# A decoder layer on 8 cores: the first FFN's second pass normalised ahead, and the sums of squares of the mixing norm taken inside the last down projections

## What was changed

- Pass 0 and pass 1 read their normalised inputs from different regions (`H1`, `H2`). Own tokens' x is loaded through two staging tiles `XST`, a chunk at a time, twice: beside blocks 12 to 19 of pass 0 for the squares, beside blocks 23 to 30 for the scalings. The sums of squares of `f1o` follow blocks 13 to 20 on TensorE.
- The squares of `mixp` and `mixo` follow each update of x in the last group of down projections; the sums stand on TensorE behind down projection `c + 2`, and the last two chunks' sums behind the first matmuls of the next stage.
- The scalings of `mixp` are spread over blocks 0 to 3 of pass 1.
- After pass 1 the fills of head 0 run without a norm between them, those of own tokens ordered by half; `K` of each half waits for that half's norm.
- The store of x to HBM (`spill`) is issued in four parts during the last down projections, no longer as one store after `mixo`.

```diff
@@ -114,7 +114,14 @@
     for o in (1, 0):
         out += [('K', hd, comp, o, t) for comp in range(2) for t in range(2)]
         out += [('V', hd, o, pair) for pair in range(4)]
-    return out + [('Q', hd, comp, t) for comp in range(2) for t in range(2)]
+    out += [('Q', hd, comp, t) for comp in range(2) for t in range(2)]
+    if hd > 0:
+        return out
+    for t in range(2):
+        out[8 + 6 * t:14 + 6 * t] = [('K', hd, comp, 0, t) for comp in range(2)] + [('V', hd, 0, 2 * t + k) for k in range(2)] + \
+                                    [('Q', hd, comp, t) for comp in range(2)]
+    return out
 def conv_fills(c):
...
+        H1 = bf(o_R1, 16384).rearrange("p (c t) -> p c t", c=16)
+        H2 = bf(o_R2, 16384).rearrange("p (c t) -> p c t", c=16)
+        HFFN = (H1, H2, H2)
...
+        XST = [fp(m + i * 2048, 1024) for i in range(2)]
...
@@ -293,14 +306,16 @@
         SITES = {
-            'f1p': (X, 16, 2, T, P_FFN1, H, D), 'mixp': (X, 16, 2, T, P_MIX, HP, D),
-            'f1o': (X, 16, 2, T, P_FFN1, H, D), 'mixo': (X, 16, 2, T, P_MIX, H, D),
-            'xa': (None, 16, 2, T, P_XA, H, D), 'mem': (MT, 16, 1, 256, P_MEM, MH, D),
-            'f2': (None, 16, 2, T, P_FFN2, H, D), 'fin': (None, 16, 2, T, P_FIN, None, D),
+            'f1p': (X, 16, 2, T, P_FFN1, H1, D), 'mixp': (X, 16, 2, T, P_MIX, HP, D),
+            'f1o': (None, 16, 2, T, P_FFN1, H2, D), 'mixo': (X, 16, 2, T, P_MIX, H2, D),
+            'xa': (None, 16, 2, T, P_XA, H2, D), 'mem': (MT, 16, 1, 256, P_MEM, MH, D),
+            'f2': (None, 16, 2, T, P_FFN2, H2, D), 'fin': (None, 16, 2, T, P_FIN, None, D),
         }
         def site_in(site, c, sl):
             src = SITES[site][0]
+            if site == 'f1o':
+                return XST[c % 2][:, sl]
             return xin(c, sl) if src is None else src[:, c, sl]
         def site_out(site, c, t, sl):
@@ -324,14 +339,22 @@
                 src, nchunk, ntile, tw = SITES[site][:4]
                 for t in range(ntile):
                     for c in range(nchunk):
-                        if site == 'mixo' and c % 4 == 0:
-                            fill_group(FILLS[4 * t + c // 4])
                         e.wait_ge(*after('sq', site, t, c))
                         e.matmul(PS[bank + t][:, 0:tw], ONES, SQ[c % 4][:, 0:tw], start=c == 0, stop=c == nchunk - 1
                                  ).then_inc(done('stat', site, t, c), 1)
+            def stat(site, c, bank):
+                for t in range(2):
+                    e.wait_ge(*after('sq', site, t, c))
+                    e.matmul(PS[bank + t], ONES, SQ[(2 * c + t) % 4], start=c == 0, stop=c == 15).then_inc(done('stat', site, t, c), 1)
             def ffn(p, site):
                 f = 2 if p == 2 else 1
+                H = HFFN[p]
                 for g in range(NG):
                     nj = len(group(p, g))
                     for j in group(p, g):
@@ -342,29 +365,45 @@
                                     e.wait_ge(*after(evac, p, j - 1, t))
                             order = [(kc, t) for t in range(2) for kc in range(16)] if j == 0 else \
                                     [(kc, t) for kc in range(16) for t in range(2)]
+                            if p == 1 and j == 0 and a == 1:
+                                e.wait_ge(*after('ms', 'mixp', 1))
                             for kc, t in order:
                                 if j == 0 and a == 0 and kc == 0:
                                     e.wait_ge(*after('nrm', site, t, 15))
+                                    if p == 1 and t == 1:
+                                        stat('mixp', 14, 2)
+                                        stat('mixp', 15, 2)
                                 mm = e.matmul(PS[2 * a + t], bv[:, a, kc, :], H[:, kc, tsl(t)], start=kc == 0, stop=kc == 15)
                                 if kc == 15:
                                     mm.then_inc(done(kind, p, j, t), 1)
+                        if p == 0 and 13 <= j <= 20:
+                            if j == 13:
+                                e.wait_ge(*after('xup', 0, 0, 15, 1))
+                            for c in range(2 * (j - 13), 2 * (j - 13) + 2):
+                                stat('f1o', c, 6)
                     for c in range(16):
                         bv = weights(('dn', f, g, c, p))[:, 0:nj * 128].rearrange("p (j m) -> p j m", j=nj)
                         if c == 0:
                             e.wait_ge(*after('actb', p, g * GJ + nj - 1, 1))
-                            if g == 0:
+                            if g == 0 and p != 1:
                                 e.wait_ge(*after('ms', site, 1))
+                        if p == 0 and g == 1 and c == 1:
+                            e.wait_ge(*after('ms', 'f1o', 1))
                         b = 4 + 2 * (c % 2)
                         for t in range(2):
                             if c >= 2:
                                 e.wait_ge(*after('xup', p, g, c - 2, t))
                             elif g > 0:
                                 e.wait_ge(*after('xup', p, g - 1, 14 + c, t))
+                            elif p == 1:
+                                e.wait_ge(*after('xup', 0, 3, 14 + c, t))
                         for jj in range(nj):
                             for t in range(2):
                                 mm = e.matmul(PS[b + t], bv[:, jj, :], ACTB[:, jj, tsl(t)], start=jj == 0, stop=jj == nj - 1)
                                 if jj == nj - 1:
                                     mm.then_inc(done('dn', p, g, c, t), 1)
+                        if p < 2 and g == 3 and c >= 2:
+                            stat(('mixp', 'mixo')[p], c - 2, 2)
             def proj2(kind, key, bv, bank, src, *tag):
@@ -383,6 +422,8 @@
                     e.wait_ge(*after(*evacuated(FILLS[n - 2])))
                 else:
                     e.wait_ge(*after('xup', 1, 3, 15, n))
+                if fill in (('K', 0, 0, 0, 0), ('K', 0, 0, 0, 1)):
+                    e.wait_ge(*after('nrm', 'mixo', fill[4], 15))
                 if kind == 'K':
                     _, hd, comp, o, t = fill
                     bv = weights(('k', hd)).rearrange("p (k m) -> p k m", k=16)
@@ -403,6 +444,8 @@
                     for kc in range(16):
                         mm = e.matmul(bank, bv[:, kc, comp * 128:(comp + 1) * 128], hown(kc, t), start=kc == 0, stop=kc == 15)
                 else:
+                    if fill == ('cC', 0, 0):
+                        e.wait_ge(*after('halo'))
                     mm = conv_group(fill, bank)
                 mm.then_inc(done(*fill), 1)
@@ -501,14 +544,12 @@
             e.wait_ge(M.sem('ldc'), 16)
             stats('f1p')
             ffn(0, 'f1p')
-            stats('mixp')
-            stats('f1o')
             ffn(1, 'f1o')
-            stats('mixo', 4)
-            for fill in head_fills(0)[8:]:
-                if FNUM[fill] == 8:
-                    e.wait_ge(*after('halo'))
+            for n, fill in enumerate(head_fills(0)):
                 fill_group(fill)
+                if n == 0:
+                    stat('mixo', 14, 2)
+                    stat('mixo', 15, 2)
             for hd in range(8):
                 attention(hd)
             finish(7, QORDER[-1], [])
...
@@ -626,14 +667,21 @@
                 src, nchunk, ntile, tw = SITES[site][:4]
                 for t in range(ntile):
                     for c in range(nchunk):
-                        if t == 0 and site in ('f1p', 'f1o') and c % 4 == 0:
-                            e.wait_ge(M.sem(f'ldx{c // 4}'), 16 if site == 'f1p' else 32)
-                        if site == 'mixo' and c % 4 == 0 and 4 * t + c // 4 > 0:
-                            evacuate(FILLS[4 * t + c // 4 - 1])
+                        if t == 0 and site == 'f1p' and c % 4 == 0:
+                            e.wait_ge(M.sem(f'ldx{c // 4}'), 16)
                         square(c % 4, SQ[c % 4][:, 0:tw], site_in(site, c, slice(t * tw, (t + 1) * tw)), 'sq', site, t, c)
                         n_sq[c % 4] = ('stat', site, t, c)
-                    e.wait_ge(*after('ms', site, t))
-                    e.activation(out=RS[t][:, 0:tw], in_=RS[t][:, 0:tw], func=AF.Sqrt).then_inc(done('sqrt', site, t), 1)
+                    root(site, t, tw)
+            def root(site, t, tw=T):
+                e.wait_ge(*after('ms', site, t))
+                e.activation(out=RS[t][:, 0:tw], in_=RS[t][:, 0:tw], func=AF.Sqrt).then_inc(done('sqrt', site, t), 1)
+            def chunk_squares(site, c):
+                for t in range(2):
+                    k = (2 * c + t) % 4
+                    square(k, SQ[k], site_in(site, c, tsl(t)), 'sq', site, t, c)
+                    n_sq[k] = ('stat', site, t, c)
             def ffn(p):
                 for j in range(NJ):
@@ -641,7 +689,20 @@
                         e.wait_ge(*after('gate', p, j, t))
                         if j > 0:
                             e.wait_ge(*after('actb', p, j - 1, t))
```

(118 more changed lines are left out.)

## The program it belongs to

```
x  = x + 0.5 * (silu(rms(x) @ Wgate) * (rms(x) @ Wup)) @ Wdown      # FFN 1, inner width 5504
h  = rms(x); z = h @ W_mix_in        # q | k | v | conv B | conv C | conv x | gates
x  = x + W_mix_out(gated sum of causal differential attention and causal conv)
x  = x + cross_attention(rms(x), rms(mem));  x = x + 0.5 * swiglu2(rms(x));  out = rms(x)

def rms_norm(x, g, eps=1e-6):
    return x * rsqrt(mean(x * x, axis=-1) + eps) * g
```

## Baseline

| | |
|---|---|
| median time (3 runs) | 4921.78 us |
| fastest run | 4919.68 us |
| profiled execution, its own time | 4920.85 us |
| its span (slowest core) | 4919.2 us |
| spans of the 8 cores | 4908.9 to 4919.2 us |
| TensorE busy | 4537.9 us (92%), 22976 matmuls |
| VectorE busy | 1257.4 us (26%) |
| ScalarE busy | 687.3 us (14%) |
| mean busy share of the DMA engines, slice by slice | 10% to 50% |
| bytes read from and written to HBM | 652 MB |

### Its profile

The page is one execution under the profiler, slowest core; times in us unless marked ns, Lnnn a source line. Parts: engine busy times, 40 slices in busy tenths (PEclk is TensorE's granted clock), DMA queues, the critical chain, the costliest instruction groups (busy, mean ns, idle before and its releaser), DMA issues.

```text
span 4919.2 us, 56300 instructions; the slowest of 8 cores (4908.9 to 4919.2 us)
## 1 busy us (share of the span) xinstructions
PE 4537.9 (92%) x22976; PEld 2227.3 (45%) x22976; DVE 1257.4 (26%) x1802; ACT 687.3 (14%) x1246; POOL 263.5 (5%) x490
## 2 busy tenths in 40 slices
PE   3999999949999999899999889999996789999995
PEld 1444444414444444465656555544443234444442
DVE  2021111150201111345444543211113521020213
ACT  2000000030000000234434310000002200000001
POOL 0000000000000000000000000000000000000000
PEclk9999999969999999999999999999998799999997
DMA  5353535343535353511111124444464333443533
GB/s 116 61 91 59 94 57 97 55 100 66 86 60 95 57 97 55 127 34 27 36 37 28 27 52 78 74 77 77 77 141 75 59 60 61 84 79 66 88 56 95
DMA packets 83065, 351.85 MB, mean 72 GB/s; under 512 B 8064, under 2 KB 10368, under 8 KB 62720
## 3 DMA queue, kind: packets, MB, share of 16 engines
q0 software_dynamic: 69984, 303.72, 36.3%
q1 hardware_dynamic: 12832, 44.53, 2.8%
HBM read 635.13 MB, written 16.78 MB: 133 GB/s over the span
## 4 chain that ended last, share of the span: by engine, by line
PE 89%; DVE 5%; issue 2%; DMA 2%; ACT 1%; another core or an unknown queue 0%; DVEq 0%; ACTq 0%; SPq 0%; POOLq 0%
PE ps L348 36%; PE ps L365 18%; PE ps L373 12%; PE ps L390 5%; PE ps L417 5%; PE ps L398 4%; DVE arena L800 3%; PE ps L404 2%; PE ps L414 2%; PE ps L442 1%; PE ps L427 1%; DVE arena L797 1%; DMA arena<-x_oth 1%; PE ps L436 1%; PE ps L605 1%
## 5 line engine op out<-in xcount | busy, mean ns | idle before, releaser
L348 PE MATMUL ps<-arena 128*128 128x512 bf16 x8256 | 1798.0, 381 | 46.0 <-DVE arena L800 46.0
L348 PEld LDWEIGHTS ps<-arena 128*128 128x128 bf16 x8256 | 810.7, 98 | 1031.3 <-issue 66.5
L365 PE MATMUL ps<-arena 128*128 128x512 bf16 x4128 | 892.9, 379 | 19.0 <-DVE arena L813 19.0
L365 PEld LDWEIGHTS ps<-arena 128*128 128x128 bf16 x4128 | 403.1, 98 | 508.8 <-issue 24.6
L373 PE MATMUL ps<-arena 128*128 128x512 bf16 x2688 | 582.0, 380 | 4.6 <-DVE arena L970 3.7
L813 DVE TENSOR_TENSOR arena<-ps,arena 128x512 bf16<-128x512 f32 x258 | 166.5, 686 | 1617.4 <-PE ps L348 1617.4
L1037 POOL DMA_DIRECT2D arena<-wbig x485 | 262.6, 542 | 4569.5 <-PE ps L348 1913.6
L644 ACT ACTIVATE arena<-ps 128x512 f32<-128x512 f32 x258 | 140.4, 594 | 2345.7 <-PE ps L348 2345.7
L820 DVE SCALAR_TENSOR_TENSOR arena<-ps,arena 128x512 f32<-128x512 f32 x384 | 247.5, 686 | 663.6 <-PE ps L365 663.6
L373 PEld LDWEIGHTS ps<-arena 128*128 128x128 bf16 x2688 | 263.2, 98 | 323.2 <-issue 7.5
L390 PE MATMUL ps<-arena 128*128 128x512 bf16 x1024 | 230.5, 382 | 18.0 <-DVE arena L949 17.2
(11 more groups left out here) (86 smaller groups left out, 1675.0 us busy)
## 6 DMA issues: line engine op xcount, KB each, us to landing
arena<-wbig POOLq DMA_DIRECT2D x157, 1024.0 KB, 9.4
arena<-wbig POOLq DMA_DIRECT2D x136, 512.0 KB, 4.9
arena<-wbig POOLq DMA_DIRECT2D x144, 352.0 KB, 4.1
arena<-wbig POOLq DMA_DIRECT2D x48, 320.0 KB, 4.0
arena<-x_oth SPq DMA_DIRECT2D x4, 2048.0 KB, 47.5
arena<-x_own SPq DMA_DIRECT2D x4, 2048.0 KB, 16.8
xspill<-arena SPq DMA_DIRECT2D x1, 8192.0 KB, 36.2
arena<-xspill SPq DMA_DIRECT2D x4, 2048.0 KB, 27.2
```

Of the source, the lines that this page charges most:

```text
L348: mm = e.matmul(PS[2 * a + t], bv[:, a, kc, :], H[:, kc, tsl(t)], start=kc == 0, stop=kc == 15)
L365: mm = e.matmul(PS[b + t], bv[:, jj, :], ACTB[:, jj, tsl(t)], start=jj == 0, stop=jj == nj - 1)
```

## A guess before measuring

The prediction took TensorE to bound the kernel: 4921 us, less 85 between the passes and 5 behind pass 1, plus 1 for late K weights, gave 4832 us, 1.8% faster, range 4817 to 4848.

## Timing with the edit

New time over old: 0.9803, so faster.

| | before | after |
|---|---|---|
| time, median of undisturbed runs | 4920.2 us | 4833.4 us |
| ratio of the fast runs (95% interval) | 1 | 0.9803 (0.9767 to 0.9839) |
| profiled execution, its own time | 4920.85 us | 4833.56 us |
| span of the slowest core | 4919.2 us (core 0) | 4832.0 us (core 7) |
| mean span of the 8 cores | 4914.8 us | 4829.0 us |

The kernel became 86.8 us, 1.8%, faster by the first row. Undisturbed are executions in which no die was held up at a lower clock than the other.

The account below looks back on a forecast made before the run.

Parts of the forecast that it names:

- a saving of 85 us between the two passes of the first FFN: Between pass 0 and pass 1: the whole 98.7 us boundary goes, less 13.8 us of moved sums; saved 85 us.
- 5 us behind the second pass: Behind pass 1: a wait of 12 us and a slow restart of 1.4 replace 18.6 us; saved 5 us.
- 1 us given back: Behind pass 1: the store beside the last down projections' weights may delay the first K weights; 1 us allowed.
- within 2%: Outcome class for the whole kernel: time within 2% of before, chance 0.79; faster by over 2% 0.18, slower 0.03.
- 64 x 0.216 = 13.8 us for the sums of squares: In TensorE's stream: 64 sums of squares that stood in the wait now cost 0.216 us each, 13.8 us.
- The slow restart behind the new wait: Behind pass 1: after the remaining wait of 12 us, TensorE restarts slowly, costing 1.4 us.
- The forecast's way to end slower: 32 staged loads come late beside weights, each holding TensorE 3 us or more: 96 us or more, 4928 us; slower 0.03.

## Looking back

### Why the prediction was close, and where it missed

**The forecast.** It said 4832 us, 1.8% less, from a saving of 85 us between the two passes of the first FFN, 5 us behind the second pass, and 1 us given back. The kernel took 4833.4 us, 86.8 us less than before, where 89 had been forecast. Up to the start of attention the sum came true nearly term by term; the step from there to the time of the slowest core did not, and part of the closeness is luck (see "What missed"). The likeliest class was given as "within 2%". The change is far outside the noise (the spans of all eight cores fell, on average from 4914.8 to 4829.0 us), but the ratio of 0.9803 (0.9767 to 0.9839) lies across the 2% line, so that it does not settle the class; without the one execution of 4969.6 us in it the ratio would be 0.982.

**Main cause: TensorE no longer stands still between the passes.** Before, it had finished pass 0 at 992.4 us and could only start the second half of block 0 of pass 1 at 1091.8. After, it starts block 0 in the same instant in which it ends pass 0 (1005.59 us on core 0) and runs 511 matmuls on at 0.216 us each. From the first steady matmul to the first down projection of pass 1, core 0 takes 84.9 us less; 85 was forecast. Three pieces of work stood in that wait, and each was put back alone:

- with own tokens' scalings and the loads that feed them put back between the passes, the kernel took 4887.9 us, +54.5 us. This is the largest piece: 14 of the 16 chunks are then loaded while TensorE waits;
- with all scalings of the other tokens' mixing norm put ahead of the first product of pass 1, it took 4850.1 us, +16.7 us, as one wait of 15.0 us on VectorE and a slow restart;
- with the squares and sums of that norm put back as a block between the passes, it took 4845.3 us, +11.9 us, although 32 sums then left TensorE's stream.

They add up to 83 us, near the 84.9 of the boundary. That need not come out exactly, since each was put back with the others moved away, and the parts overlap differently then.

**The price was sized rightly.** The forecast charged 64 x 0.216 = 13.8 us for the sums of squares that moved into TensorE's stream. With each of them done twice the kernel took 13.2 us more in one run, and pass 0 itself grew by 13.0 us on core 0 for its 60 sums (60 x 0.216 = 13.0). Sums of squares on TensorE do not ride in its waits.

**Behind the second pass little was won, for the reason that was given, with two sizes off.** Here 17.2 us of wait before the own tokens' projections were exchanged for a wait of 12.0 us before the fourth block of projections. ScalarE issues both square roots ahead of its second copy out of PSUM; the second root needs a mean that VectorE writes only behind 16 scalings (10.7 us) of the first half; the copy frees the bank that the fourth block needs. With both means written first the wait was gone, attention began 14.6 us earlier on average over the cores, and the kernel took 4818.0 us, 15.4 less. The stretch as built gave 5.7 us on core 0 where 5 was forecast, but that is two errors against each other. The slow restart behind the new wait was put at 1.4 us, its price behind the old one, and took 2.6. Against that, before the change TensorE also waited among the sums of the second half: four of them started 0.5 to 0.7 us apart, at the pace of ScalarE's squares behind its first root, where 0.216 is a matmul's slot. The forecast left these 1.4 us out, and they went too. The chain of core 0 before the change:

```profile
2011.17 0.67 ACT arena L623 x2
...
2012.21 0.63 ACT arena L623
...
2012.97 0.38 PE ps L330
```

So 17.2 + 1.4 + 1.4 became 12.0 + 2.6: 5.4 of the 5.7 us.

**What missed.** The step that failed is the one from the savings to the time: the forecast took one core's savings for those of the slowest core, and put everything behind the start of attention at nothing. Up to there it holds: the first scores came 89.1 us earlier on average over the eight cores (85.3 to 91.2, core 0: 90.3), where 89 was forecast. But from there to the end, where TensorE does the same matmuls in both kernels, the changed kernel's profiled execution took 3.3 us longer on average (core 0: 0.4 less, core 7: 8.1 more), so that the mean span fell by 85.8 us and the slowest by 87.2. Of core 7's 8.1 us, 4.4 lie at one wait for weights in the cross attention and in the slow matmuls right behind it. The longest wait there was 1.7 us on core 7 before and 4.4 after, and 4.2 us on core 0 before and 2.4 after (core 7 before, core 7 after):

```profile
PE ps L569 <- DMA arena<-wbig: 3.2, 2, 1.7
...
PE ps L610 <- DMA arena<-wbig: 5.2, 2, 4.4
```

So it differs from core to core in either kernel. Nor is core 7 always the last one: in seven undisturbed executions of the kernel before it was core 0, 1, 5 or 6, in eight of the changed kernel 0, 2, 6 or 7. The mean span over these executions is 4913.6 and 4829.2 us, 84.4 less. What makes the stages behind the start of attention longer is open.

Second, the sum held nothing for own tokens' scalings on VectorE in pass 0. They cost little: with them there, TensorE waits 2.0 us instead of 1.6 ahead of the third group of down projections, and on cores 5 and 7 of the profiled execution it then ran about eight matmuls at half the clock, so that the group took 77.8 us instead of 76.1. With the scalings put back between the passes the wait was 1.6 us again and no core had the slow start.

Third, the 1 us for late K weights did not come: the store of x beside them made the DMA engines fully busy there (1.00 of core 0's stretch from 1910.6 to 1923), but TensorE began the first K block 0.8 us behind the last sum, held by VectorE's last update, as before the change; the chain of core 0 has no DMA there, and core 7, the slowest, waited 0.4 us for these weights. The store was not tried alone.

These errors differ in sign: 1.4 us of a wait left out and the 1 us for the weights against 1.2 us of restart, up to 2 us in pass 0 and 3.3 us behind the start of attention. That the total came within 2 us is in part luck.

**What the rivals said.** The forecast's way to end slower was that the staged loads of own tokens' x come late beside the weights and hold ScalarE or VectorE in every block. In the changed kernel TensorE had no wait from these loads in pass 0, and with 30 of the 32 cut to an eighth it took 4832.0 us, 1.4 us less, a bound on what their bytes cost. Their median from issue to landing was 10.4 us:

```profile
arena<-x_own SPq DMA_DIRECT2D x32, 512.0 KB, 10.4
```

A block takes 13.8 us and two chunks are used in one, so the load that is asked for as a chunk is used has landed before the next block asks.

**The clock.** Of each removed wait a part was the restart. Before, the granted clock stood at half in the longest waits (0.50 from 1020 to 1060 us), and the 64 matmuls behind pass 1 took 15.25 us instead of 13.8. After, it stands at 1.00 on core 0 across the boundary between the passes (from 990 to 1120 us) and falls in the stall behind pass 1; the windows of core 0 show it (stretch, its length, TensorE busy, its weight loads, VectorE, ScalarE, GpSimd, granted clock, DMA share, GB/s):

```profile
1910.60:1923.00 12.40, 11.38 (x52) 5.02 (x52) 5.74 (x6) 3.66 (x5) 0.53 (x1) 1.00 1.00 175
1923.00:1934.70 11.70, 0.00 (x0) 0.00 (x0) 10.88 (x17) 1.32 (x3) 0.00 (x0) 0.63 0.99 220
1934.70:1940.80 6.10, 6.05 (x18) 2.33 (x19) 6.00 (x6) 0.28 (x1) 0.00 (x0) 0.59 0.14 53
1940.80:1997.00 56.20, 55.54 (x384) 37.28 (x382) 8.35 (x15) 10.11 (x17) 1.17 (x3) 1.00 0.21 38
```

Sixteen matmuls after the stall took 6.02 us instead of 3.46: 2.6 us of restart, where the forecast had allowed 1.4. The values between a half and one are stretches that hold both levels, 1.2 and 2.4 GHz. The Trainium skill, "TensorE: Matmul & The Clock Gate", section "What's actually happening", describes the same two levels and says that the throttled one is the default, from which activity releases the engine; this case's windows agree (0.59 in the stretch that follows the idle one, 1.00 after it).

The root behind the mean costs ScalarE a table load of 1.28 us ahead of 0.64 us of work in the changed kernel. The Trainium skill, "ScalarE: Activation LUTs", section "What ACT_TABLE_LOAD costs", gives about 1283 ns for the load; the trace agrees.

### What to carry to other kernels

Price a boundary by the time at which the bounding engine stops and the time at which it goes on, then add to its stream every instruction that the change moves there, at its measured slot: here a boundary that had cost 98.7 us, less 13.8 us of sums, gave 85 us, and 84.9 were measured. When work is spread behind the next stage's first blocks, follow each in-order engine's queue past the moved instructions: two roots ahead of one copy cost 12.0 us of wait and 2.6 of restart, and the cure was to write both means first. Where the metric is the slowest core, read a saving on all cores: one core's span fell by 90.7 us, the mean by 85.8 and the slowest by 87.2, and single cores differ by several us from one execution to the next in stages that the change leaves alone.

### What had not been expected of the hardware

With own tokens' scalings put back between the passes, a load of 512 KB that was issued behind the end of pass 0, while weights were being fetched, took 14.4 us, and the six behind it took 3.7 to 4.7 us. With the sums of the other tokens' mixing norm put back there, TensorE did 32 of them in 22 us at ScalarE's pace and then ran the next stage at 0.216 us a matmul at once, while after 12 us of no work at all the first 16 took 6.02 us instead of 3.46. And a wait of 2.0 us in place of 1.6 was followed by about eight matmuls at half the clock on two of the eight cores of the changed kernel, and on five where only the order of the means behind pass 1 was another.
